# Delta-rule chunks in a streaming block: the query-key scores emptied by VectorE, the block inversion behind them, and gate matmuls moved

**Profiler page.** One profiled execution on the slowest core, in us unless ns is written; L12 is line 12 of the kernel. 1 busy time (PEld: TensorE's weight loads), 2 busy tenths in 40 slices (PEclk: granted clock), 3 DMA queues, 4 the chain that ended last, 5 costly groups with the idle time before them and its releaser, 6 DMA issues.

```text
span 816.4 us, 14143 instructions
## 1 busy us (share of the span) xinstructions
PE 758.2 (93%) x5547; PEld 608.0 (74%) x5547; DVE 337.2 (41%) x777; ACT 269.6 (33%) x497; POOL 307.6 (38%) x350
## 2 busy tenths in 40 slices
PE   5999999989989999999999999988999999988885
PEld 4987788868868877788888887866777777756652
DVE  6467652364574673336513424472112222111136
ACT  5343242381571668513313345420111101110012
POOL 2774525532431245055452454333333332332112
PEclk9999999989989999999999999999999999999998
DMA  9856832402220261465477275689999999999976
GB/s 251 155 108 123 238 98 52 103 3 51 53 44 8 54 155 25 80 187 123 104 155 206 52 232 155 259 316 341 394 395 390 389 383 389 384 390 378 389 303 248
DMA packets 74345, 166.59 MB, mean 204 GB/s; under 512 B 18838, under 2 KB 46310, under 8 KB 66344
## 3 DMA queue, kind: packets, MB, share of 16 engines
q1 hardware_dynamic: 65856, 150.34, 58.4%
q0 software_dynamic: 5392, 9.61, 3.5%
q10 hardware_dynamic: 3032, 5.74, 2.2%
HBM read 156.98 MB, written 16.97 MB: 213 GB/s over the span
## 4 chain that ended last, share of the span: by engine, by line
PE 61%; DMA 26%; ACT 4%; DVE 4%; POOL 2%; issue 2%; SPq 1%; POOLq 0%; DVEq 0%; ACTq 0%
DMA arena<-in_w_exp_up 23%; PE bank L1078 13%; PE bank L1080 13%; PE bank L1079 13%; PE bank L1071 12%; PE bank L1429 3%; ACT hT L1521 1%; DMA arena<-y_half 1%; PE bank L1439 1%; PE bank L1119 1%; ACT rows L1521 1%; PE bank L1229 1%; PE bank L1171 1%; POOL w_low L895 1%; POOL w_low L875 1%
## 5 line engine op out<-in xcount | busy, mean ns | idle before, releaser
L875 POOL TENSOR_TENSOR ring_low<-ring,w_high 128x512 fp32r<-128x512 f32 (+1 forms) x64 | 83.4, 1304 | 121.8 <-ACT w_high L1521 117.7
L1078 PE MATMUL bank<-h_hi,w_high 128*128 128x512 f32 x296 | 121.6, 411 | 0.4 <-ACT arena L1635 0.4
L1079 PE MATMUL bank<-h_lo,w_high 128*128 128x512 f32 x296 | 117.7, 398 | 0.0
L1429 PEld LDWEIGHTS bank<-arena,hT 128*64 128x64 f32 x1728 | 98.3, 138 | 24.7 <-issue 12.5
L1429 PE MATMUL bank<-arena,hT 128*64 128x128 f32 x1728 | 102.3, 277 | 8.8 <-DMA arena<-in_w_exp_up 6.9
L875 POOL TENSOR_TENSOR w_low<-ring,w_high 128x512 fp32r<-128x512 f32 x56 | 75.7, 1352 | 59.4 <-ACT w_high L1521 55.3
L2193 DVE SCALAR_TENSOR_TENSOR rt<-rt,bank 128x128 f32<-128x128 f32 x32 | 9.2, 288 | 175.4 <-ACT rt L1766 175.4
L1521 ACT ACTIVATE w_high<-ring 128x2048 fp32r<-128x2048 f32 (+1 forms) x32 | 58.7, 1836 | 59.9 <-PE bank L1080 40.1
L1078 PEld LDWEIGHTS bank<-h_hi,w_high 128*128 128x128 f32 x296 | 57.0, 193 | 15.9 <-issue 3.5
L1080 PE MATMUL bank<-h_hi,ring_low 128*128 128x512 f32 x168 | 68.2, 406 | 0.0
L1079 PEld LDWEIGHTS bank<-h_lo,w_high 128*128 128x128 f32 x296 | 56.9, 192 | 11.2
(11 more groups left out here) (330 smaller groups left out, 1340.5 us busy)
## 6 DMA issues: line engine op xcount, KB each, us to landing
arena<-in_w_exp_gate SPq DMA_DIRECT2D x27, 1024.0 KB, 13.2
arena<-in_w_exp_up SPq DMA_DIRECT2D x27, 1024.0 KB, 17.0
arena<-in_w_exp_down SPq DMA_DIRECT2D x27, 1024.0 KB, 19.1
ring<-in_w_in SPq DMA_DIRECT2D x33, 512.0 KB, 6.5
ring<-in_w_exp_gate SPq DMA_DIRECT2D x5, 1024.0 KB, 14.2
ring<-in_w_exp_up SPq DMA_DIRECT2D x5, 1024.0 KB, 17.4
ring<-in_w_exp_down SPq DMA_DIRECT2D x5, 1024.0 KB, 20.4
xres<-in_x SPq DMA_DIRECT2D x8, 512.0 KB, 7.1
```

Source lines behind the costliest of these rows:

```text
L875: after(pool.tensor_tensor(low, full, high, ALU.subtract), w_lo if kk == KD - 2 else step["pool"])
L1078: pe.matmul(o, l_hi, r_hi, start=(n == 0), stop=False)
L1079: pe.matmul(o, l_hi, r_lo, start=False, stop=False)
L1429: ins = pe.matmul(bank[CAP * half:CAP * half + CAP, 1, P * n:P * n + P], xgT[:, x, kk, :], w[:, kk, P * half:P * half + P], start=(kk == 0 ...
```

**Starting point.**

- median of 3 runs: 818.85 us (818.68 to 818.98)
- profiled execution: 818.85 us, span 816.4 us
- TensorE matmuls busy: 758.2 us, 93% of the span
- VectorE / ScalarE / GpSimd busy: 337.2 / 269.6 / 307.6 us
- chain that ended last: TensorE 61%, DMA 26%, ScalarE 4%, VectorE 4%, GpSimd 2%

**Task.**

```python
kk = jnp.einsum('bhnld,bhnmd->bhnlm', kc, kc)
lhs = jnp.eye(CHUNK) + bc[..., :, None] * kk * decay_strict
rhs = jnp.concatenate([bc[..., None] * vc, (bc * gamma)[..., None] * kc], axis=-1)
sol = lax.linalg.triangular_solve(lhs, rhs, left_side=True, lower=True, unit_diagonal=True)
u0, w = sol[..., :B_VAL_DIM], sol[..., B_VAL_DIM:]
aqk = jnp.einsum('bhnld,bhnmd->bhnlm', qc, kc) * decay_incl
def step(state, inp):
    u = u0n - w @ state
    o = gn * (q @ state) + aqk @ u
    state = gl * state + kd^T @ u
```

**Modification.**

`qk` leaves `ON_ACT`: VectorE now empties it, in one operation per head (norm, decay and copy together), in the code that it shares with `kk`. ScalarE's copies of qk and GpSimd's product are gone, and so is the semaphore between them (`scored`). `invert_blocks` is called behind qk of chunk a, no longer behind tA of chunk b. P no longer waits for `aqk_ready` on VectorE. Of the pieces of gate A, none stands behind kk of chunk b (three before), one behind tA of chunk a (none before), 11 behind tv of chunk b (14 before), and two instead of one behind P and PX of chunk b at the second and third level.

```diff
-    if k in ("kk", "tv") and job[1] % 2:
-        return 3 if k == "kk" else 14
+    if k == "tv" and job[1] % 2:
+        return 11
+    if k == "tA" and not job[1] % 2:
+        return 1
     if k in ("P", "PX") and job[1] % 2:
-        return 1
+        return 1 if job[2] < 1 else 2
...
-ON_ACT = {"o2", "qk", "tAT", "tk", "tv", "w", "u", "ty", "ga", "gb", "pt", "pv", "aq", "ak", "av", "cq", "xs", "xp"}
+ON_ACT = {"o2", "tAT", "tk", "tv", "w", "u", "ty", "ga", "gb", "pt", "pv", "aq", "ak", "av", "cq", "xs", "xp"}
...
-                if k == "qk":
-                    pool.wait_ge(scored, c + 1)
-                    scores = work["aqk"][:, c % 2]
-                    after(pool.tensor_tensor(scores, scores, work["e"][:, c % 2], ALU.mult), aqk_ready)
...
-                if k == "qk":
-                    if c >= 2:
-                        job_done(act, ("o2", c - 2))
-                    for h in range(B_HEADS):
-                        n = 4 * c + h
-                        copy(work["aqk"][:, c % 2, h], oh4[:, h], scored if h == 3 else step["act"], scale=rk16[:, n:n + 1])
-                    tell(e)
...
-                if k == "kk":
-                    b = c % 2
-                    dve.wait_ge(dec_ready, 4 * (c // 2) + b + 1)
+                if k in ("kk", "qk"):
+                    b, dst, dec = c % 2, *(("x", "a") if k == "kk" else ("aqk", "e"))
+                    dve.wait_ge(dec_ready, 4 * (c // 2) + b + (1 if k == "kk" else 3))
                     for h in range(B_HEADS):
-                        ins = stt(out=work["x"][:, b, h], in0=oh4[:, h], scalar=rk16[:, 4 * c + h:4 * c + h + 1], in1=work["a"][:, b, h], op0=ALU.mult, op1=ALU.mult)
-                        mark(ins) if h < 3 else after(ins, ap_ready)
+                        ins = stt(out=work[dst][:, b, h], in0=oh4[:, h], scalar=rk16[:, 4 * c + h:4 * c + h + 1], in1=work[dec][:, b, h], op0=ALU.mult, op1=ALU.mult)
+                        mark(ins) if h < 3 else after(ins, ap_ready if k == "kk" else aqk_ready)
                     tell(e)
+                    if k == "qk" and not b:
+                        invert_blocks(c // 2)
                 if k == "tA":
...
                     tell(e)
-                    if c % 2:
-                        invert_blocks(c // 2)
                 if k in ("P", "PX"):
                     b, width = job[1] % 2, LEVELS[job[2]]
                     x, xt = work["x"][:, b], work["xt"][:, b]
-                    if job[::2] == ("P", 0):
-                        dve.wait_ge(aqk_ready, job[1] + 1)
```

More of the change, by code:

```diff
@@ L539, in program @@
         diagonal_ready, x0_ready = sem("diagonal_ready"), sem("x0_ready")
-        scored, aqk_ready, kside_ready, v_ready = sem("scored"), sem("aqk_ready"), sem("kside_ready"), sem("v_ready")
+        aqk_ready, kside_ready, v_ready = sem("aqk_ready"), sem("kside_ready"), sem("v_ready")
         o1_ready, o_raw, y_ready, state_ready = sem("o1_ready"), sem("o_raw"), sem("y_ready"), sem("state_ready")
```

**Effect.** Slower: a run takes 2.5% more time than it did.

The changed kernel takes 839.74 us (median of four runs, 837.37 to 840.76) against 818.76 us before: 1.0252 times as long, 95% interval 1.023 to 1.0275, so 21.0 us more. The forecast was 841.5 in 837 to 846. A second series on another chip gave 837.9 against 818.43, 1.0239 (1.0219 to 1.0259), 19.5 us more. The profiled execution is the slowest of its series, 842.26 us with a span of 840.5.

The account below looks back on a forecast made before the run. TensorE, busy from 285 to 500 us, then DMA for the expert weights leave no room downstream. First pair +12.0, second +11.6, pieces and waits -0.9 make +22.7 us on 818.85: 841.5 us, range 837 to 846.

Parts of the forecast that it names:

- The wait: TensorE's tv1, first pair: waits for qk1's bank until VectorE has done the inversion and qk1; starts at 180.15 us.
- qk0 free of cost: VectorE ahead of the inversion: qk0's 1.2 us fit into its 2.28 us idle; inversion still starts at 166.19.
- The freed 2.0 us of the inversion: VectorE's inversion: without GpSimd's product of qk two stretched operations shorten, 2.0 us less (bounds 0 and 2.3), ending at 178.85.
- Idle ahead of tv1: TensorE between tv0 and tv1: 14.5 us idle, from 165.62 to 180.15, instead of 1.24; 14.5 in the second pair too.
- a case without cost: Clock falling earlier, by the idle ahead of tA0: slower qk and tk would only fill the wait for tv1.
- the sign: Two waits of L1284 of 14 to 15 us each for VectorE's queue at L589, ending at about 180 and 250.
- Gaps ahead of tA: TensorE ahead of tA0 and tA2, three pieces gone: 2.35 us instead of 0.2, and 2.7 instead of 0.5.
- The clock: Low clock over the pieces behind tv1: same 2.55 us per pair as before, no difference; bounds -2.55 to +3.95 per pair.
- Nothing downstream hides it: Behind the delta part: no room, the list's jobs start the expert loads; rows from 300 us on later by 22 to 23.
- The rival of a hidden delay: Expert weight stream independent of TensorE's jobs: no change at 818.9 us, chance 0.02, or between 822 and 836, chance 0.04.
- The faster one, tv1 not held: tv1 not held behind the inversion, follows tv0 at 165.62: -3.7 us in all, 815 us; chance 0.05.
- The low clock through all eleven pieces: Pieces behind tv1 all at the lower clock: 3.95 us more for each pair, 849.4 us; chance 0.05.

Follow-up runs that it names:

- the separate run: Kernel before, with GpSimd's product of the scores of qk with the decay covering 8 elements of each row instead of 512; 819.2 us in one run.
- the second profile: Profile from the repeat of the changed kernel as it is, nothing edited, in the second series on another chip; 837.9 us, ratio 1.0239 to the kernel before.

**Why the prediction was right, and where a term was off.**

- **The wait.** tv1 held by qk1's bank behind the inversion: 179.88 against 180.15 forecast, in a profile whose tA0 is 0.31 us earlier. That this is the cause is shown by the two runs that move the call, one so that the wait goes and one so that it moves to tv0, and by the run that takes the pieces from behind it.
- **qk0 free of cost.** Its four operations fill VectorE's wait for the diagonals, which shrinks from 2.28 to 0.72 us, and the transpose starts at 165.87 against 166.19.
- **The freed 2.0 us of the inversion.** 165.87 to 178.61 is 12.74 us, against 14.67; forecast 12.67, and the separate run shows the cause. The page "SBUF — State Buffer" of the Trainium skill, section "SBUF: two separate sides", states the exclusion for a VectorE instruction with two SBUF inputs, and the trace agrees: 0.28 instead of 1.31 us.
- **Idle ahead of tv1.** 14.5 was forecast; the column has 12.89 and 13.20. The start of tv1 is right; the low clock fell earlier, over tA1 and qk (3.11 us instead of 1.95), and took 1.5 us of the wait; tk, tAT and tv0 ran at full clock again (2.35 us for their 20, in both profiles). The forecast had that as a case without cost, and it was. In the second profile the waits are 14.39 and 13.25, so of the four only one is in the 14 to 15 us that were named as the sign.
- **Gaps ahead of tA.** 2.35 and 2.7 were forecast; 2.07 and 2.44 by the idle column, which is 0.2 to 0.3 less by the way of counting.
- **The clock: this term was mis-sized.** The sum had kept the 2.55 us of each pair as no difference. The 33 matmuls took 190.16 - 180.65 = 9.51 and 258.76 - 249.53 = 9.23 us, against 10.15 in the sum: 1.6 us less in all. The window from 184 to 186 has the clock back at

```profile
184.00:186.00 2.00, 2.00 (x8) 1.57 (x8) 0.00 (x0) 0.00 (x0) 0.00 (x0) 0.85 0.00 0
```

  so 0.85 means 0.6 us at the lower level, which ended at 184.6, 4.7 us behind the start of tv1, against 6.0 in the kernel before (169.47 to 175.5). In the second pair it is 4.1 us, in the second profile 3.2 and 3.3. With 1.6 us less the sum is 21.1, and the trace has 21.4 at the first expert, the medians 21.0. In the second profile the same term is 2.6 us less, the sum 20.1, and the first expert 20.2 late.
- **Nothing downstream hides it.** The first expert is late by all of it. The rival of a hidden delay is out.
- **The rivals.** The faster one, tv1 not held, was priced at 815, with P0 at 177.4; with the call moved behind qk1 the kernel takes 815.1, with P0 at 176.60. It was a right price for another kernel. The low clock through all eleven pieces did not come.
- My expectations for experiments missed their ranges four times, always by something that the sum for the change had not needed: the low clock that moves onto other matmuls (two runs), and the bank that the tanh frees (two runs).

**What to carry to other kernels.**

When an engine's part of a job goes to another engine, list what that engine does ahead of it in its own queue: a semaphore that frees a buffer is as late as the longest thing queued before it, and every in-order engine behind the buffer stands still with it. Work put in as cover must be counted against its own buffers; here 16 pieces fit and the next one waited for a third engine. With that wait came about as much again in low clock. The place of one call was worth 25 us, and the gain that the move had aimed at was there all the time.

**What the runs showed of the hardware.**

- Behind the waits ahead of tv TensorE's granted clock was at its lower level, and the cost fell on whatever ran next: 2.55 us on the pieces, 1.3 us on P0, nothing on qk where TensorE would have waited anyway. It lasted 6.0 us behind the restart in the kernel before, and 4.7, 4.1, 3.2 and 3.3 in the four pairs of the changed kernel's two profiles, so it is a term with a spread. Behind short waits it did not always come: in the six profiles without pieces behind kk, the gap of 2.1 us ahead of tA0 was followed by the low level in three and not in the other three, the gap of 2.4 us ahead of tA2 in all six. What decides it is not shown.
- A copy of VectorE with one SBUF input seems to have been held up by GpSimd as well. In the second pair of the changed kernel the seed copy took 1.27 us, while GpSimd split weights (L877):

```profile
233.78 1.27 DVE L1862 COPY rows<-cst 128x128 f32<-128x128 f32 x1
```

  In the first pair it took 0.23. ScalarE had the diagonals ready at 234.51, and the transpose behind the copy started at 235.09 instead of about 234.6: 0.5 us. Four such copies in the profiles took 0.94 to 1.27 us, and each ended just as GpSimd's next operation of the split started (235.05 here, 234.27, 234.38 and 166.29 in the others); the others took 0.23 to 0.25. No run takes the split away, so this is read from the times alone. The page "SBUF — State Buffer" of the Trainium skill, section "SBUF: two separate sides", counts VectorE instructions in a two-port mode to those that exclude GpSimd; that this copy runs in one is not shown here.
- The stretch of the expert weights, bound by DMA, took 240.6 and 245.3 us in the two profiles of the changed kernel: 4.7 us apart, as much as many a change.
